# Chunks of the output projection moved directly behind the scores in an attention loop

## The diff under test

In each step the chunk of the output projection is issued directly behind the scores, ahead of the transposes of the probabilities. Before, chunks 1 to 3 stood between these transposes and the values, and chunk 0 behind the values. The jobs of transposes keep their place, and no other engine's program changes.

```diff
                 if v == 0:
                     warm(WARM[1], JB)
 
+                if v in CHUNKS and CHUNKS[v][0] in ADD_NO:
+                    job(*CHUNKS[v])
                 if v in CHUNKS and CHUNKS[v][0] in TRANSPOSED:
                     job(*CHUNKS[v])
                 if v < NV:
                     probs_t(v)
-                product = CHUNKS[v] if v in CHUNKS and CHUNKS[v][0] in ADD_NO else None
-                if product and product[1] > 0:
-                    job(*product)
                 if v >= LAG:
                     values(v - LAG)
-                if product and product[1] == 0:
-                    job(*product)
```

## The computation

```python
def reference(x, g_mix_norm, w_in, ..., g_out, w_out, g_ffn_norm, w_ff1, w_ff2):
    h = rms_norm(x, g_mix_norm[l])
    z = h @ w_in[l]
    q, kc, vc, ksl, vsl, kwn, vwn, gate_logits, zu, zv = jnp.split(z, split_pts, axis=-1)
    ...
    p_w = masked_softmax(s_w, mw)                 # 8 heads, causal; the selected branch likewise
    o_win = jnp.einsum('bhgcqk,bckhd->bcqhgd', p_w.astype(vwin.dtype), vwin)...
    ...
    o_attn = (gates[..., 0:1] * o_cmp + gates[..., 1:2] * o_sel + gates[..., 2:3] * o_win)...
    ...
    o_mix = zu * sv.reshape(B, S, MIX_WIDTH)
    o = jnp.concatenate([rms_norm(o_attn, g_out[l, :ATTN_WIDTH]),
                         rms_norm(o_mix, g_out[l, ATTN_WIDTH:])], axis=-1)
    x = x + o @ w_out[l]
    h = rms_norm(x, g_ffn_norm[l])
    x = x + jnp.square(jax.nn.relu(h @ w_ff1[l])) @ w_ff2[l]
```

## The kernel as it stood

| | |
|---|---|
| time, median of 3 runs | 592.18 us (591.4 to 592.53) |
| the profiled execution's own time | 591.32 us |
| its span | 589.6 us |
| PE busy | 579.4 us (98%) |
| PEld (weight loads) busy | 510.8 us (87%) |
| DVE busy | 434.5 us (74%) |
| ACT busy | 350.9 us (60%) |
| POOL busy | 76.0 us (13%) |
| granted TensorE clock | 1.0 in all slices |

### Its profile

How to read it: one execution, slowest core, us unless ns; L and a number is a source line. 1 busy time by engine, 2 the same in 40 slices (tenths; PEclk the granted TensorE clock), 3 DMA queues, 4 the chain that set the end, 5 groups by cost and what they waited for, 6 DMA issues and landing times.

```text
span 589.6 us, 9285 instructions
## 1 busy us (share of the span) xinstructions
PE 579.4 (98%) x3561; PEld 510.8 (87%) x3561; DVE 434.5 (74%) x692; ACT 350.9 (60%) x605; POOL 76.0 (13%) x102
## 2 busy tenths in 40 slices
PE   8999999999999999999999999999999999999997
PEld 7777777888799788898999999999998888888886
DVE  3799881686678677757967675557699996898674
ACT  6866552638465657546673387743597556555551
POOL 0560000000000000000320202211023123020200
PEclk9999999999999999999999999999999999999999
DMA  8933247251213011001997857997889989977862
GB/s 304 340 100 121 95 142 257 100 209 43 68 40 109 1 36 37 2 1 42 190 198 216 164 194 159 190 197 170 205 137 188 211 165 206 238 147 237 171 203 108
DMA packets 25165, 87.57 MB, mean 149 GB/s; under 512 B 3025, under 2 KB 3313, under 8 KB 25121
## 3 DMA queue, kind: packets, MB, share of 16 engines
q0 software_dynamic: 9856, 35.38, 32.5%
q1 hardware_dynamic: 15120, 51.59, 25.3%
q10 hardware_dynamic: 144, 0.00, 0.0%
HBM read 84.87 MB, written 2.10 MB: 147 GB/s over the span
## 4 chain that ended last, share of the span: by engine, by line
PE 85%; DVE 5%; DMA 3%; issue 2%; ACT 2%; POOL 2%; SPq 1%; DVEq 0%; ACTq 0%
PE ps L411 24%; PE ps L413 23%; PE ps L412 23%; PE ps L2018 4%; PE ps L2006 2%; DMA xT<-in_xt 2%; PE ps L1968 1%; PE ps L1877 1%; PE ps L1969 1%; DMA pe_sb<-in_cmp_pe 1%; POOL rope_k L579 1%; PE ps L1734 1%; PE ps L1840 1%; PE ps L1949 1%; PE ps L1929 1%
## 5 line engine op out<-in xcount | busy, mean ns | idle before, releaser
L984 ACT ACTIVATE w_hi_sb<-raw 128x1024 fp32r<-128x1024 f32 x112 | 118.6, 1060 | 114.8 <-PE ps L413 93.7
L1511 DVE TENSOR_TENSOR w_lo_sb<-raw,w_hi_sb 128x1024 fp32r<-128x1024 f32 x112 | 136.8, 1222 | 65.5 <-ACT w_hi_sb L984 65.3
L628 POOL DMA_DIRECT2D raw<-in_w_ff x64 | 55.2, 863 | 384.1 <-DVE w_lo_sb L1511 359.7
L411 PE MATMUL ps<-w_hi_sb,a_hi 128*128 128x512 f32 x224 | 87.1, 389 | 0.0
L412 PE MATMUL ps<-w_lo_sb,a_hi 128*128 128x512 f32 x224 | 87.1, 389 | 0.0
L413 PE MATMUL ps<-w_hi_sb,a_lo 128*128 128x512 f32 x224 | 87.1, 389 | 0.0
L411 PE MATMUL ps<-w_hi_sb,ht_hi 128*128 128x512 f32 x192 | 81.7, 426 | 0.9 <-DVE w_lo_sb L1136 0.4
L411 PE MATMUL ps<-ht_hi,w_hi_sb 128*128 128x256 f32 (+1 forms) x272 | 79.1, 291 | 0.0
L413 PE MATMUL ps<-ht_hi,w_lo_sb 128*128 128x256 f32 (+1 forms) x272 | 78.8, 290 | 0.0
L412 PE MATMUL ps<-ht_lo,w_hi_sb 128*128 128x256 f32 (+1 forms) x272 | 78.7, 289 | 0.0
L413 PE MATMUL ps<-w_hi_sb,ht_lo 128*128 128x512 f32 x192 | 75.3, 392 | 0.0
(11 more groups left out here) (233 smaller groups left out, 1094.4 us busy)
## 6 DMA issues: line engine op xcount, KB each, us to landing
raw<-in_w_ff POOLq DMA_DIRECT2D x64, 512.0 KB, 6.2
raw<-in_w_ff SPq DMA_DIRECT2D x48, 512.0 KB, 4.2
raw<-in_w SPq DMA_DIRECT2D x23, 512.0 KB, 4.3
xs<-in_x SPq DMA_DIRECT2D x8, 512.0 KB, 7.6
raw<-in_cmp_w SPq DMA_DIRECT2D x8, 512.0 KB, 4.6
xT<-in_xt SPq DMA_DIRECT2D x3, 512.0 KB, 9.1
raw<-in_w_c SPq DMA_DIRECT2D x4, 304.0 KB, 3.0
out_y<-xs SPq DMA_DIRECT2D x2, 512.0 KB, 3.6
```

Of the source, the lines that this page charges most:

```text
L411: pe.matmul(out, l_hi, r_hi, start=start, stop=False)
L628: pool.dma_start(raw[:, n % RAW, :], (w_ff1, w_ff2)[stage - 1][k, q], accum_op=ALU.add, max_dma_last_dim=8192).then_inc(raw_added[n % RAW] ...
L984: act.activation(w_hi_sb[:, FS[j], :], raw[:, j, :], ACT.Copy).then_inc(w_hi, 1)
L1511: dve.tensor_tensor(w_lo_sb[:, FS[j], :], raw[:, j, :], w_hi_sb[:, FS[j], :].bitcast(F32), ALU.subtract).then_inc(w_lo, 1)
```

## Measured

Change in run time: +0.37%.

The changed kernel takes 593.8 us (median of 9 runs, 593.63 to 594.9) against 592.18 us; the ratio is 1.0037, 95% interval 1.0026 to 1.0047. It is slower by about 2.2 us. The times of either kernel fall into two groups about 1.2 us apart, and 592.18 lies in the upper group of its kernel and 593.8 in the lower, so the medians differ by only 1.6 us, while the means of nine runs each, 591.9 and 594.1 us, differ by the 2.2 us that fit the ratio. In the profiled executions the span goes from 589.6 to 591.9 us, at the same full clock.

A forecast was written before the change was run, and what follows sets the result against it. The prediction took TensorE to bound the kernel where the change acts. Terms of -1.3, +0.5 and +1.4 us, with weight loads even, summed to +0.6 us: 592.8 us, in a range of 591.0 to 594.4 us.

The forecast's parts named there:

- TensorE bounds the loop: In the loop, TensorE is busy for 115.89 of 119.0 us, so only the idle 3.1 us can be won.
- A chunk ahead of the transposes of the probabilities gives the exponentials time: At the transposes' weight loads, 0.8 us of the long wait and about 0.5 us of short ones won: -1.3 us.
- At step 2 the first chunk comes too early for the copies of the bank: At step 2, chunk 0 reaches bank 3 earlier while two copies of 1.29 us end no sooner: +0.5 us.
- At hand-overs from one job of the projection to the next: Chunk 0 waits about 0.2 us for VectorE's addition at each of some seven hand-overs: +1.4 us.
- That case: Where VectorE is behind, busy for 23.25 of 29 us, one hand-over may wait longer; covered by the range.
- Reordered weight loads: On TensorE, the changed order of weight loads was taken as even, with no gain or loss.
- The strongest way to the other side: ScalarE runs ahead, VectorE's additions start earlier, nearly all waits close: about 590.4 us; faster by over 0.2% had chance 0.16.

## Afterwards

### Why the prediction came out as it did

What was forecast: +0.6 us, 592.8 us, most likely within 0.2% of no change; slower by more than 0.2% had a chance of 0.27. What was measured: 593.8 us, ratio 1.0037 (1.0026 to 1.0047), slower by 0.37%. The time lies in the range and on the forecast side, but the change is clear of noise, and the sum was too small by more than a factor of three. That the time lies in the range is in part luck: one gain and several losses were all larger than forecast or not in the sum, and they offset each other.

The main cause of the slowdown is that the first chunk of each projection job now stands directly behind the scores and there waits for the one PSUM bank that all jobs share (7.57 us of waits in the loop against 5.82 us, of which the waits of first chunks went from about 1.1 to 5.1 us). With the first chunks put back behind the values and the other three left as changed, the kernel took 589.48 us against 591.3 us before the change on the same chip (ratio 0.9966, 0.9954 to 0.9977); with the first chunks alone moved ahead it took 595.23 us (1.0065, 1.005 to 1.008). The move of chunks 1 to 3 is a gain of about 1.8 us, that of chunk 0 a loss of about 3.9 us.

The steps one by one, by an account of the loop from the start times in TensorE's timeline. The loop grew from 121.01 to 123.60 us. A wait is the time by which a group of matmuls starts later behind its predecessor than such a pair usually does, and flow is the rest.

- TensorE bounds the loop, so that only its idle time can be won or added to. Right about the bound: the matmuls are the same and the whole difference is on TensorE's timeline, 1.75 us in waits and 0.84 us in the spacing of the other matmuls. The size of what can be won was too small: the forecast took it from the busy time, 3.1 us, but counted by late starts the loop before had 5.82 us of waits.
- A chunk ahead of the transposes of the probabilities gives the exponentials time, forecast -1.3 us. Right in kind, too small: their waits went from 3.07 to 1.08 us, so -2.0 us. The longest shrank only from 1.38 to 0.97 us, by 0.4 us where 0.8 us was forecast; the small ones went to almost nothing.
- At step 2 the first chunk comes too early for the copies of the bank, forecast +0.5 us. It waited 1.29 us, in place of 0.37 us and 0.60 us of the values ahead of it: +0.3 us.
- At hand-overs from one job of the projection to the next, behind VectorE's addition, forecast seven times 0.2 us, +1.4 us. This term was sized too small. The waits there went from 0.71 to 2.75 us, +2.0 us. They were not alike: the last two of the seven gained at most 0.1 us each, while two others took 0.77 and 0.74 us, 0.5 and 0.7 us more than before. At these two VectorE was in a weight split of 1.4 us and in one or two shorter instructions when the old job ended, and the addition began 0.37 and 0.67 us later. That case was named in the prediction, but left to the range, and for one hand-over.
- First chunks that follow a block of transposes for the norms in bank 3 (steps 41, 46 and 51) were not in the sum: they waited 0 before and 1.10 us after. The bank is there emptied by one or two ScalarE copies and then a VectorE copy, and chunk 0 lost the transposes and the values that had covered them. The block of transposes at step 45 waits for an addition: 0.62 us before, 1.04 us after. The blocks of transposes together went up by 0.46 us, which was not in the sum either.
- Reordered weight loads were taken as even. This holds where nothing waits, and fails at first chunks that wait. With chunk 0 ahead the flow is 116.03 us (after) and 115.93 us (chunk 0 alone ahead); with it behind the values 115.19 us (before) and 115.28 us (only chunks 1 to 3 ahead). It is +0.84 us, and not in the sum.

The last point can be read from the scores, where the 0.84 us arise. In the kernel before, a chunk 0 (L411 to L413) ran directly ahead of the scores (L1968, L1969):

```profile
173.96 0.39 PE L413 MATMUL ps<-w_hi_sb,ht_lo 128*128 128x512 f32 x1
174.19 0.28 PE L1968 MATMUL ps<-kT,qT 128*128 128x256 f32 x1
174.31 0.29 PE L1969 MATMUL ps<-kT,qT 128*128 128x256 f32 x1
```

In the changed kernel the scores follow the values (L2018), also where chunk 0 comes next:

```profile
175.12 0.56 PE L2018 MATMUL ps<-v_sb,pt_sb 128*128 128x64 f32 x4
175.49 0.37 PE L1968 MATMUL ps<-kT,qT 128*128 128x256 f32 x1
175.69 0.28 PE L1969 MATMUL ps<-kT,qT 128*128 128x256 f32 x1
175.81 0.40 PE L411 MATMUL ps<-w_hi_sb,ht_hi 128*128 128x512 f32 x1
```

From L1968 to L1969 it takes 0.12 us behind a chunk and 0.20 us behind the values; over the loop this step went from 12.80 to 13.64 us. Chunk 0, now behind the scores instead of the values, could give the same back: its own second matmul (L412) came 0.31 us behind the first where it followed the values without a wait, and comes 0.23 us behind it where it follows the scores without a wait, as at step 36:

```profile
197.45 0.34 PE L1969 MATMUL ps<-kT,qT 128*128 128x384 f32 x1
197.62 0.39 PE L411 MATMUL ps<-w_hi_sb,ht_hi 128*128 128x512 f32 x1
...
197.85 0.40 PE L412 MATMUL ps<-w_lo_sb,ht_hi 128*128 128x512 f32 x1
```

But at 11 of the 13 first chunks the first weight load itself waited for bank 3, and there it was 0.32 to 0.34 us, as from 174.12 to 174.45 us at step 22. With halved additions two of them no longer waited (steps 26 and 30), their spacing fell to 0.23 us, and the flow to 115.83 us. So most of the 0.84 us, too, belongs to the waiting and not to the order as such.

Chunks 1 to 3, which don't wait, came out even. Before the change they stood behind transposes:

```profile
164.94 0.38 PE L2006 MATMUL ps<-ident,p_sb 128*128 128x128 f32 x2
...
165.08 0.48 PE L411 MATMUL ps<-w_hi_sb,ht_hi 128*128 128x512 f32 x1
...
165.39 0.39 PE L412 MATMUL ps<-w_lo_sb,ht_hi 128*128 128x512 f32 x1
```

The 0.31 to 0.32 us from L411 to L412 shrank to 0.23 us behind the scores, and the same 0.08 us came back between the start of the transposes and that of what follows them (0.22 for 0.14 us in steps with two transposes).

The strongest way to the other side had been that VectorE's additions start earlier by as much as chunk 3 does. They don't, where VectorE's own queue decides; its order had not been changed with TensorE's. An addition placed ahead of the weight split was not tried.

The halved additions (half of the projection left out of the output) say how much of the waiting is the additions'. The changed kernel then took 591.29 us and the kernel before 589.51 us; the distance was 1.78 us. The expectation that it would shrink to 0.9 us was wrong for two reasons. The kernel before waits for additions too and won 1.8 us itself. And in the changed kernel the first chunks behind copies (2.40 us) and VectorE's lateness behind a weight split are left, which this edit doesn't touch.

That later transposes hold up VectorE may add to the loss; it wasn't measured by itself. With chunks 1 to 3 alone ahead VectorE's copies waited for transposes for 6.0 us, against 3.1 us before and 10.2 us in the changed kernel, and the kernel was faster than before, so it isn't the main cause. Nor do first chunks wait for split weights: no row of the loop shows such a wait.

The Trainium skill says in "Perfetto Trace Analysis", section "Matmuls", that independent matmul groups should rotate through different PSUM banks so that one bank is emptied under the next group's matmuls. The trace agrees with the need: here the jobs stay in one bank, and the work placed between two jobs hides the emptying. With five groups (scores, transposes or values) between the last chunk of one job and the first of the next, the seven first chunks behind an addition waited about 0.3 us in all; with four 0.71 us, with three 2.75 us and with two about 3.0 us. A second bank for the jobs was not tried: scores, transposes, values and jobs already use all eight.

### What to carry to other kernels

When a piece of work is moved forward on a bound engine, list what it waits for, and read in the trace when that wait ends, for each instance and not as a mean. Here the first piece of a job, which reuses a buffer, paid (about 3.9 us), and the later ones didn't (a gain of about 1.8 us), so treat them apart. A hand-over ends with the consumer's queue, not with the producer; look up what that engine is doing at that moment. Here the split order, first chunk late and the others early, was the fastest of the four orders, at a ratio of 0.9966 to the kernel before.

### What the runs showed of the hardware

What stands ahead of a matmul changes its spacing even where nothing waits for a semaphore. A weight load took 0.19 us, and 0.14 us for the identity of a transpose. The second of two fp32r matmuls began about 0.08 us later if the first followed fp32 transposes, 64-column matmuls of the values or the bf16 matmul of the mask (0.31 to 0.32 us from L411 to L412) than if it followed other fp32r matmuls (0.23 us). Where the first had waited for a semaphore it was 0.32 to 0.34 us, whatever stood ahead. So behind fp32r matmuls a wait costs more than the idle time that its row names: at 174.12 us the row has 0.57 us, but the start came 0.73 us later than is usual behind these scores (0.85 instead of 0.12 us from L1969 to L411), and the next matmul another 0.1 us later. A wait is best counted in starts.

The Trainium skill gives in "TensorE: Matmul & The Clock Gate", section "LDWEIGHTS (loading the stationary operand)", a time of P/1.2 ns for P columns, which makes 107 ns for 128. The trace differs for these operands: at full granted clock it shows 186 to 193 ns for the weight loads of the values and 0.19 us for those of the fp32r matmuls; the measurement decides. The bf16 weights of the mask (L1971) took 0.10 us, near the page's figure. The fp32r loads are seen in the changed kernel's timeline, and one of the bf16 loads in that of the kernel before:

```profile
171.79 0.19 PEld L412 LDWEIGHTS ps<-w_lo_sb,ht_hi 128*128 128x128 f32 x1
...
172.03 0.19 PEld L413 LDWEIGHTS ps<-w_hi_sb,ht_lo 128*128 128x128 f32 x1
```

```profile
147.35 0.10 PEld L1971 LDWEIGHTS ps<-causal,ident 128*128 128x128 bf16 x1
```
